# A streaming encoder layer on one core: modulation beside the norm stage, two chunks moved, one-hots in two bytes

**Profiler page.** How to read it: one execution, slowest core, us unless ns; L and a number is a source line. 1 busy time by engine, 2 the same in 40 slices (tenths; PEclk the granted TensorE clock), 3 DMA queues, 4 the chain that set the end, 5 groups by cost and what they waited for, 6 DMA issues and landing times. The chain is left out here.

```text
span 3516.0 us, 48471 instructions
## 1 busy us (share of the span) xinstructions
PE 3084.8 (88%) x17621; PEld 2703.4 (77%) x17621; DVE 2945.5 (84%) x6040; ACT 1037.7 (30%) x2118; POOL 1873.9 (53%) x1657
## 2 busy tenths in 40 slices
PE   6799999979688978649999999999999999999991
PEld 2368878857688978638988888888898888898880
DVE  3545566658399999969999999999999999999986
ACT  1122222232057777722222222222222222222220
POOL 0000000000068988957777777777777777777740
PEclk7799999989898999769999999999999999999995
DMA  6413421244404442499999999999999999999964
GB/s 214 155 39 49 82 55 51 85 147 165 152 22 94 103 104 63 88 321 385 387 389 370 375 399 391 383 373 372 387 384 384 382 374 374 395 394 377 371 261 155
DMA packets 431544, 883.35 MB, mean 251 GB/s; under 512 B 196594, under 2 KB 218482, under 8 KB 429898
## 3 DMA queue, kind: packets, MB, share of 16 engines
q0 software_dynamic: 153392, 556.05, 41.3%
q1 hardware_dynamic: 277914, 324.20, 28.9%
HBM read 812.27 MB, written 67.87 MB: 250 GB/s over the span
## 5 line engine op out<-in xcount | busy, mean ns | idle before, releaser
L1697 POOL DMA_INDIRECT arena<-in_expert_u,experts x512 | 698.4, 1364 | 254.0 <-issue 128.0
L1697 POOL DMA_INDIRECT arena<-in_expert_v,experts x512 | 689.1, 1346 | 260.3 <-DVE arena L1826 135.4
L1826 DVE SCALAR_TENSOR_TENSOR arena<-arena,wgt 128x1024 f32<-128x1024 f32 x508 | 650.7, 1281 | 27.5 <-DMA arena<-in_expert_v,experts 4.0
L1817 DVE CUSTOM_DVE_ANT_1 arena<-arena,h2T 128x1024 f32<-128x1024 f32 x512 | 608.6, 1216 | 19.9 <-DMA arena<-in_expert_u,experts 18.9
L1456 POOL TENSOR_SCALAR hotJ<-cst,pickT 128x128 f32<-128x128 f32 x560 | 446.7, 815 | 142.6 <-ACT pickT L1429 97.7
L1713 PE MATMUL a<-h2T_hi,uhi 128*128 128x320 f32 x2048 | 345.5, 311 | 53.3 <-DVE ulo L1832 53.3
L1735 PE MATMUL v<-vhi,whi 128*128 128x512 f32 x768 | 306.3, 399 | 77.4 <-DVE vlo L1840 68.3
L1713 PEld LDWEIGHTS a<-h2T_hi,uhi 128*128 128x128 f32 x2048 | 315.6, 189 | 59.8 <-DVE ulo L1832 54.9
L1713 PE MATMUL a<-h2T_lo,uhi 128*128 128x320 f32 x2048 | 344.4, 311 | 0.0
L1713 PE MATMUL a<-h2T_hi,ulo 128*128 128x320 f32 x2048 | 342.5, 309 | 0.0
L1713 PEld LDWEIGHTS a<-h2T_lo,uhi 128*128 128x128 f32 x2048 | 313.6, 189 | 0.0
(11 more groups left out here) (312 smaller groups left out, 5967.6 us busy)
## 6 DMA issues: line engine op xcount, KB each, us to landing
ub<-in_expert_uT SPq DMA_DIRECT2D x128, 512.0 KB, 7.0
arena<-in_expert_v SPq DMA_DIRECT2D x128, 512.0 KB, 8.2
weight_d<-arena SPq DMA_DIRECT2D x10, 4096.0 KB, 21.1
arena<-weight_d SPq DMA_DIRECT2D x128, 320.0 KB, 6.4
wa<-in_w_ada SPq DMA_DIRECT2D x10, 2048.0 KB
W<-in_w_heads SPq DMA_DIRECT2D x8, 2048.0 KB, 15.4
wq<-in_w_pq SPq DMA_DIRECT2D x4, 2048.0 KB, 17.2
arena<-in_expert_u,experts POOLq DMA_INDIRECT x512, 8.0
```

The source lines that it names most:

```text
L1697: pool.indirect_dma_start(ring[:, r, :], None, table, bass.IndirectOffsetOnAxis(experts[:, gb, k % SLOTS:k % SLOTS + 1], 0)).then_inc(land ...
L1817: dve.tensor_tensor_reduce(u, u, h2, 1.0, 0.0, ALU.mult, ALU.add, dots[:, k:k + 1]).then_inc(used, 1)
L1826: dve.scalar_tensor_tensor(dst, src, wk, dst, ALU.mult, ALU.add).then_inc(used, 1)
```

**Old kernel.**

| | us |
|---|---|
| runs | 3517.96, 3515.10, 3512.96 |
| median | 3515.1 |
| the profiled execution | 3517.75 |
| its span, first to last instruction | 3516.0 |
| modulation | 0 to 47.7 |
| norm | 47.7 to 134.7 |
| gates | 134.7 to 196.3 |
| heads | 196.3 to 755.6 |
| output | 755.6 to 910.4 |
| routing | 910.4 to 1528 |
| experts | 1528 to 3440 |
| final norm | 3440 to 3516.0 |

**Reference program.**

```python
mod = silu(c) @ w_ada + b_ada          # 9 rows (1 prompt, 8 samples) x 6144
sh1, sc1, g1, sh2, sc2, g2 = split(mod, 6)
h = layer_norm(x) * (1 + sc1) + sh1
mix, st = token_mixers(h, ...)         # gates, 4 mLSTM and 4 retention heads, @ w_out
x = layer_norm(ALPHA * x + g1 * mix, ln1_g, ln1_b)
h = layer_norm(x) * (1 + sc2) + sh2
x = layer_norm(ALPHA * x + g2 * peer(h, ...), ln2_g, ln2_b)
# peer: 8 heads, two top-16 lists of 128 keys each, top 16 of their sums, softmax g;
# sum over the chosen of g * gelu(expert_u[e] . h) * expert_v[e], 16384 experts
```

**Change tried.**

- The modulation stage is gone as a stage of its own. Its work lies in the norm stage: the loads of x come between those of chunks 0 to 3 (`LOAD`), x is normalised without scale and shift (one instruction, L469 of the changed kernel) and turned (L499) between the products (`TURN`, `NORM`). The results of chunks 0 to 3 no longer go to DRAM and back: PE turns them too (`turn`, L273) into `modT`, where scale and shift are one number a partition. They are applied to the turned x, 16 instructions of 128 x 512 for the prompt (L478), two for the samples. `hT_hi` and `hT_lo` are made afterwards, and all nine gate products (L517) stand together at the end. Chunks 4 and 5 are only loaded here.
- In the gates stage chunks 4 to 7 are multiplied, in pieces of two k (four passes), which stand between the row products. The first head's weights are loaded ahead of chunks 6 and 7, `split_hi` stands ahead of the gate functions on ACT, and `split_lo` stands in the row loop.
- Chunks 8 and 9 go to the start of the output stage (`SCALE`); their rows `sc2` are loaded there after block 1 (`sc_in`).
- The first projection of the heads stands ahead of the wait for `zeroed`. `bh` and `tab` are loaded in the heads stage.
- Routing: hotI is written raw as 0 or 1 in bf16, four compares of 128 x 128 against a bf16 copy of 0..127 (L1528), into the upper half of its f32 place; ACT reads that and writes f32. POOL writes all four hotJ of each quad, and the semaphore of the fourth is gone. The sum over 16 is no longer two reductions but a tree: additions in place of halves 8, 4 and 2 in bf16 (L1582) and a last one into `pick` in f32 (L1587).

The diff, cut to its core:

```diff
-                        modulation_phase(nc, a, sem, md, cT, cst, cst_mix[0], ones)
-                        norm_gate_phase(nc, a, o, sem, mod_d, ones, const, mix, md)
+                        norm_gate_phase(nc, a, o, sem, cT, cst, cst_mix[0], ones, const, mix, md)
...
+    def turn(self, pe, c, bank, ident):
+        pe.wait_ge(self.taken, c + 1)
+        n = WCOL // P
+        for i in range(n):
+            mm = pe.transpose(bank[:, n * c + i, :], self.out[:, c % 2, i * P:(i + 1) * P], ident[0:9, 0:9])
+        mm.then_inc(self.turned, 1)
...
-            IN_NORM = {3: FIRST, 5: FIRST + 1, 7: FIRST + 2}
+            LOAD = {0: (), 1: (0,), 2: (1, 2, 3), 3: (4, 5)}
+            TURN = {0: (), 1: (0,), 2: (1, 2), 3: (3, 4)}
+            NORM = {0: (0,), 1: (1, 2), 2: (3, 4), 3: (5, 6, 7, 8)}
...
+                sp.dma_start(cT[:, :, :], a["cT"]).then_inc(c_in, 16)
+                sp.dma_start(cst[:, :], a["consts"][:, 0:NLATE]).then_inc(cst_in, 16)
+                for c in range(FIRST):
+                    for b in LOAD[c]:
+                        load_x(b)
+                    md.load(sp, c)
+                for b in (6, 7, 8):
+                    load_x(b)
...
+                for c in (FIRST, FIRST + 1):
+                    md.load(sp, c)
...
-                    own.link(dve.scalar_tensor_tensor(xv, xv, mv[:, b % 2, 0:1], sc[:, :], ALU.subtract, ALU.mult))
...
-                    dve.scalar_tensor_tensor(xv, xv, rs[:, b % 2, :], sh[:, :], ALU.mult, ALU.add).then_inc(h_ready, 1)
...
+                        dve.tensor_scalar(xb[:, b % NX, :], xb[:, b % NX, :], mv[:, b % 2, 0:1], rs[:, b % 2, :],
+                                          ALU.subtract, ALU.mult).then_inc(h_ready, 1)
+                    md.take(dve, c, mod_bank(c))
...
+                for lo, hi in GROUP:
+                    for k in range(KC):
+                        f = hTf[:, k, lo:hi]
+                        dve.tensor_scalar(f, f, modT[:, half + k, 0:1], modT[:, k, 0:1], ALU.mult, ALU.add
+                                          ).then_inc(f_done, 1)
...
+                for c in range(FIRST):
+                    for b in TURN[c]:
+                        turn(b)
+                    md.product(pe, c, mod_bank(c))
+                    if c:
+                        md.turn(pe, c - 1, mT_ps, ident)
+                for b in range(5, NB):
+                    turn(b)
+                md.turn(pe, FIRST - 1, mT_ps, ident)
+                pe.wait_ge(g_in, 16 * (2 + SEQS))
+                for b in range(NB):
+                    pe.wait_ge(f_done, KC * (b // 4 + 1))
...
-                for c in MOD:
+                mix.load_head(sp, a, 0)
+                for c in MOD[2:]:
                     md.load(sp, c)
-                mix.load_head(sp, a, 0)
...
+                    if b < NB - 1:
+                        pieces(5 + b)
...
-                for c in MOD[1:]:
-                    md.product(pe, c, mod_bank(c))
+                pieces(PER * 4)
...
+                    if b:
+                        mix.split_lo(dve, 0, b - 1)
...
-            pe.wait_ge(zeroed, 3)
-
...
             project(0, 0, KC)
+            pe.wait_ge(zeroed, 3)
...
+            for c in SCALE:
+                md.load(sp, c)
+            for dst, part in ((g1, 2), (sh2, 3)):
...
+            md.product(pe, SCALE[0], mps[SCALE[0] % 2][:, :])
             turn(0)
+            md.product(pe, SCALE[1], mps[SCALE[1] % 2][:, :])
...
-                    ins = act.activation(hot, hot, ACT.Copy, scale=pickT[:, n // QUADS % NPT, 2, at + t:at + t + 1])
+                    ins = act.activation(hot, raw(n, t), ACT.Copy, scale=pickT[:, n // QUADS % NPT, 2, at + t:at + t + 1])
...
-                for t in range(3 + n % 2):
+                for t in range(4):
...
-                        if n % 2 == 0:
-                            dve.tensor_scalar(hotJ[:, n % NH, 3, :], iota, pickT[:, tb, 1, at + 3:at + 4], None,
-                                              ALU.is_equal).then_inc(hotJ3_ready, 1)
-                        dve.tensor_tensor(hotI[:, n % NH, :, :], iota.unsqueeze(1).broadcast_to([P, 4, NK]),
-                                          pickT[:, tb, 0, at:at + 4].unsqueeze(2).broadcast_to([P, 4, NK]),
-                                          ALU.is_equal).then_inc(hotI_raw, 1)
+                        for t in range(4):
+                            ins = dve.tensor_scalar(raw(n, t), iota_b[:, :], pickT[:, tb, 0, at + t:at + t + 1], None,
+                                                    ALU.is_equal)
+                        ins.then_inc(hotI_raw, 1)
...
+                for half in (8, 4, 2):
+                    for c in range(2):
+                        ins = dve.tensor_tensor(eqs[c][:, :, :, 0:half], eqs[c][:, :, :, 0:half],
+                                                eqs[c][:, :, :, half:2 * half], ALU.add)
+                    own.link(ins)
+                    hot(1)
                 for c in range(2):
-                    ins = dve.tensor_reduce(pick[:, c, :].rearrange("p (h k) -> p h k", h=PH), eqs[c], AX, ALU.add)
-                    hot(1)
+                    ins = dve.tensor_tensor(pick[:, c, :].rearrange("p (h k) -> p h k", h=PH), eqs[c][:, :, :, 0],
+                                            eqs[c][:, :, :, 1], ALU.add)
```

More of the change, by code:

```diff
@@ L238, in __init__ @@
         self.prod_done, self.taken = sem("m_prod"), sem("m_taken")
-        self.stored = [sem(f"m_st{i}") for i in range(2)]
+        self.stored, self.turned = [sem(f"m_st{i}") for i in range(2)], sem("m_turn")
     def load(self, sp, c):
@@ L438, in _, with load_x @@
             @block.sync
             def _(sp):
-                for b in range(NB):
+                def load_x(b):
                     if b >= NX:
@@ L467, in _, with copy_hT @@
+                sp.dma_start(cst_mix[:, :], a["consts"][:, NLATE:NKEEP]).then_inc(late_in, 16)
+                for c in (FIRST, FIRST + 1):
+                    md.load(sp, c)
+                sp.wait_ge(late_in, 16)
             @block.scalar
             def _(act):
+                act.wait_ge(c_in, 16)
+                act.activation(e[:, :, :], cT[:, :, :], ACT.Exp, scale=-1.0).then_inc(exp_done, 1)
+                def copy_hT(b):
+                    act.wait_ge(hT_ps, b + 1)
+                    for i in range(2):
+                        cp = act.activation(hTf[:, 4 * i:4 * i + 4, b * P:(b + 1) * P], hold[b % 2][i][:, :, :], ACT.Copy)
+                    cp.then_inc(hT_done, 1)
@@ new lines, in _ @@
+                dve.wait_ge(mT_ready, 1)
+                dve.wait_ge(hT_done, NB)
+                half = NT // 2
+                for lo, hi in GROUP:
+                    for k in range(KC):
+                        f = hTf[:, k, lo:hi]
+                        dve.tensor_scalar(f, f, modT[:, half + k, 0:1], modT[:, k, 0:1], ALU.mult, ALU.add
+                                          ).then_inc(f_done, 1)
+                f = hTf[:, :, NP * P:NTOK].rearrange("p k (s t) -> p k s t", t=SLEN)
@@ new lines, in _ @@
+                shape = [P, KC, SEQS, SLEN]
+                own.link(dve.tensor_tensor(f, f, modT[:, half:NT, 1:9].unsqueeze(3).broadcast_to(shape), ALU.mult))
+                dve.tensor_tensor(f, f, modT[:, 0:half, 1:9].unsqueeze(3).broadcast_to(shape), ALU.add
+                                  ).then_inc(f_done, KC)
+                for n, (lo, hi) in enumerate(GROUP + ((NP * P, NTOK),)):
+                    for i in range(2):
+                        rows = slice(4 * i, 4 * i + 4)
+                        dve.wait_ge(hi_done, KC * n + 4 * i + 4)
+                        dve.tensor_tensor(hT_lo[:, rows, lo:hi], hTf[:, rows, lo:hi], hT_hi[:, rows, lo:hi].bitcast(F32),
+                                          ALU.subtract)
@@ L575, in _, with pieces @@
                 sp.wait_ge(m_stored, 32)
+            PIECE = 2
+            PER = KC // PIECE
             @block.tensor
             def _(pe):
-                md.product(pe, MOD[0], mod_bank(MOD[0]))
+                at = [0]
+                def pieces(upto):
+                    for i in range(at[0], upto):
+                        c, k = MOD[i // PER], i % PER * PIECE
+                        md.product(pe, c, mod_bank(c), k, k + PIECE)
+                    at[0] = upto
+                pieces(3)
                 pe.wait_ge(lf_ready, 1)
@@ L607, in _ @@
                 act.activation(g["t"], g["t"], ACT.Ln, bias=1.0).then_inc(ln_ready, 1)
+                for k in range(KC):
+                    mix.split_hi(act, 0, k)
                 act.wait_ge(args_ready, 1)
@@ L611, in _ @@
                 ins.then_inc(exps_ready, 1)
-                for k in range(KC):
-                    mix.split_hi(act, 0, k)
             @block.vector
@@ L1083, in _ @@
             pool.memset(eps[:, 1:2], LN_EPS).then_inc(eps_ready, 1)
+            for c in SCALE:
+                md.store(pool, c)
             for b in range(NB):
@@ L1196, in _ @@
```

(1 more changed line is left out.)

233 lines of the change are left out of this document (90 added, 143 removed).

**Estimate beforehand.** The DMA engines bound the expert stage, which earlier gains shift whole. Norm -57.7, gates -15.4, heads -0.9, output +17.2 and routing -18.4 sum to -75.2: 3517.75 to 3442.6, or 3440 after adjusting to the median; range 3422 to 3475.

**After the run.** The edit saved 1.5% of the run time.

The changed kernel took 3464.7 us (median of four, 3458.7 to 3465.6) beside 3516.5 for the one before: a ratio of 0.9846, interval 0.9828 to 0.9864, or 54 us faster. Run again later beside other kernels it gave 3452.6 (median of five) against 3517.8: 0.9814, interval 0.9800 to 0.9827, or 65 us. The forecast was 3440, a gain of 75, with a range of 3422 to 3475. The direction and the range held; the gain was overestimated by 10 to 20 us.

The account below looks back on a forecast made before the run.

Parts of the forecast that it names:

- What bounds it, and how gains pass on: Expert stage: DMA engines busy 98% of 1912 us, so gains or losses ahead of it shift it whole.
- Up to the gate products: Norm stage: loads, chunk products, turns and the first eight scalings lead to the first gate product at 56.8 us.
- Gate products: End of the norm stage: nine groups in a row take 19.8 us, bounds 16.7 and 30.8; stage ends at 77.0.
- two at the first and seven at the second: 19.8: Norm stage: two gate-product groups at the lower clock level (3.42 us each), seven at the higher (1.85), 19.8 us.
- Gates: Gates stage: first row product at 8.7 us, eight steps of 2.6; 46.2 instead of 61.6 us, -15.4.
- PE needs 0.56 plus 1.76 to 2.42: Gates stage row loop: PE's time per step for row product and four-pass piece, 2.3 to 3.0 us; 2.6 taken.
- Output: Output stage: two chunk products at its start delay DVE's first step; stage longer by 17.2 us (13 to 20).
- Tree: Routing: adds take 3.1 against 4.5 us, -1.4; -1.1 taken in rounds 1 to 7 and the last.
- One-hots: Routing: four bf16 compares at 0.16 us make 0.64 a quad instead of 0.70; -1.2 a round, counting only in the last.
- The tail: End of routing: PE's last quad and the weight store come earlier, 0 to -9.5 us, -7 taken.
- The start gains less: Rival, norm and gates stages: lower-clock gate products +11, row steps of 3.0 +3, late chunks +4; 3458 us; chance 0.15.
- The two about the port: Routing rivals: DVE pays 0.1 more per compare beside POOL, 3480 (0.10); or waits 0.30 each, shut out, 3608 (0.05).

Follow-up runs that it names:

- p_only: The changed kernel with the routing stage of the kernel before; 3476.4 us, 0.9896 of the kernel before.
- n_fill: The changed kernel with chunk 4's product moved from the gates stage into PE's wait ahead of the gate products; 3457.6 us, 0.9840 of the kernel before.
- n_mix: The changed kernel with chunk 4 multiplied in PE's wait and one k of chunk 5 behind each of the first eight gate-product groups; 3467.4 us, 0.9872 of before.
- n_swap: The changed kernel with gate weights loaded and up to 512 tokens streaming past, the result turned back by nine small transposes; 3440.3 us, 0.9793 of before.
- o_back: The changed kernel with chunks 8 and 9 moved from the output stage back into the gates stage; 3457.2 us, 0.9821 of the kernel before.
- r_tree: The kernel before with only the tree of additions in place of the two routing reductions; 3509.5 us, 0.9990 of the kernel before.
- r_bf: The kernel before with only hotI as four bf16 compares, hotJ still divided between POOL and DVE; 3509.2 us, 0.9976 of the kernel before.

**Why the prediction was right and wrong.**

- **What bounds it, and how gains pass on.** Right as far as it can be told: p_only, with its routing as before, gave 36.5 (31 to 43) of the 41 that its stages had gained, and the expert stage kept its DMA share, 0.97. Only its opening grew shorter, by the earlier store.
- **Up to the gate products.** Right, 57.06 against 56.8. The scalings took 0.54 each, 0.45 from start to start, between the bounds (0.42 taken).
- **Gate products.** The term "two at the first and seven at the second: 19.8" failed. It had two rows, one at each level, and counted the higher one seven times, with no more reason than that PE has fewer gaps now. The trace of before had the two levels nearer to half and half, 24.3 us in all, 4.5 more than the term; and there the groups stood apart, between turns and chunk products. Nine groups in a row were all at the lower level: 30.86, the high bound as worked out. That is 11.1 of the missing microseconds; n_fill and n_mix show that the wait ahead of them makes up 2.0 of it and that wide products among them are no cure, and n_swap that the work itself can be had for less.
- **Gates.** The step "PE needs 0.56 plus 1.76 to 2.42" was mis-sized: the row product has two passes and costs 1.06 from start to start, which the earlier trace rows showed as 1.12 for x2. With 1.81 a step is 2.87 and PE-bound, not 2.6: 2.0 in the loop. The rest of the 5.1 lies ahead (10.2 instead of 8.7 to the first row product: the lower level lasts to 93.2, so that the first 12 passes of chunk 4 take 7.69) and behind the loop (16.3 instead of 14.7).
- **Output.** Right: first product 11.2 after the stage's start (10.9), 9.82 for it, DVE's first step at 41.3 after the start (42), the stage +16.8 (+17.2). The 12.2 from the first o product to DVE's step was 11.55, since before it held a wait for the shift rows. o_back shows that it is the price of the move, no loss of it.
- **Tree.** Right in mechanism, mis-sized: 3.56 instead of 3.1, since the two short adds take 0.31 each and not 0.20. It is paid in every round, and it isn't absorbed: -9.0 in r_tree against -1.4 - 8 x 1.1 = -10.2.
- **One-hots.** The 0.64 a quad is what it costs without POOL (0.161 each). Beside POOL it is 0.184 each, and over all 160 quads 0.73 from start to start, where the old ones had 0.70; as busy time it is 0.83 both. So DVE paid 0.03 more a quad instead of 0.06 less. That nothing is gained in the rounds was forecast for another reason, that DVE waits for PE.
- **The tail.** -7 was right: 6.4 on average over the runs' expert stages, and in the two traces compared first PE's first product there came 6.4 us sooner after the routing's end (24.4 instead of 30.8), though the stage as a whole showed none of it (1940.4 and 1941.3). That POOL's last instructions were caught under DVE's long two-input ones was read rightly; why POOL was so late there was not seen. Over the whole stage its instructions were stretched by DVE's f32 compare, and no longer are (707 ns instead of 815), so that it is done before the long ones start.
- **The rivals.** "The start gains less" came closest and in its main part: the lower clock, +11, and row steps of 3.0. Its third part, late chunks, didn't happen. The two about the port fell: the bf16 compares paid 0.02 beside POOL, not 0.1 (0.184 against 0.161), and no compare waited for a POOL instruction of 600 (longest 455). The 4840 ns that the second of them read as one instruction of POOL were seven, all under L1551: there POOL was the side that waited. The rule of the Trainium skill, "SBUF — State Buffer", section "SBUF: two separate sides", is that whichever of the two engines starts first has the pair of ports for its whole instruction while the other fully blocks. It isn't borne out by L1528, if that is an instruction that takes the pair, which no row tells; POOL's 4.84 and 2.41 us under L1551 and L1555 fit it.

The two misses at the start sum to 16 us: 3440 + 16 = 3456, between the two measured medians, 3464.7 and 3452.6. In the two traces compared first the expert stage's 7.3, by the forecast's boundary, comes on top, and heads, output and routing each take back 0.4: 22.4, as between 3442.6 and 3465.0. The 7.3 lies within the spread of that stage between runs of equal code, so a single trace could as well have come out near 3456.

**What to carry to other kernels.**

When work is gathered in one place, its price isn't that of the scattered pieces: those had run at either level of PE's clock, 24.3 us in all, and the row in a stretch of its own ran at the lower one throughout, 30.9 us. Add up all of a line's rows before you choose a price from two of them. Wide passes set among the narrow ones didn't help (n_mix); turning the operands round, so that the long side streams past, did (n_swap). Price an instruction that comes as x2 in the trace as two, and check each loop step against every engine, not only the one that bounded it before. Where a stage is followed by one that the DMAs bound, look at when its last store goes out and not at when the stage ends: r_bf left the stage's length alone and gained 8 us.

**What the runs showed of the hardware.**

- PE with 8-column passes in a row, no idle time: granted clock 0.50 over 31 us (57 to 88), and again 0.50 over 35.5 us with two 512-column passes behind every 16. Begun at 1.00 behind a product (n_fill, n_mix), it fell with PE busy throughout. 512-column passes over the same data: 0.90.
- POOL's compare of 128 x 128 lasts 590 ns at the least; its mean in the stage was 815 with DVE's f32 compare of two tensor inputs and 707 with compares of bf16 data with a scalar. Under two DVE instructions of 128 x 2048 bf16 with two inputs it took 4.84 us.
- bf16 additions of 128 x 256 and 128 x 128 with strided operands start 0.31 and 0.30 us apart, 128 x 512 0.34 and 128 x 1024 0.61: below 512 elements the length hardly matters.
